# The mixing stage of a hybrid attention / gated-delta block: the odd chunk's inverse root is taken at the next chunk's exponentials, the first head is written out of the loop, and four smaller edits

## Chip, cores and metric

The kernel runs on one core of one Trainium2 chip. The time is device microseconds (us) of that core for one whole execution, the median over several runs. Its engines are TensorE (PE; its weight loads are PEld), VectorE (DVE), ScalarE (ACT), GpSimd (POOL) and SyncE (SP, which issues most of the DMAs). An engine executes its own instructions in order; the engines wait for each other by semaphores.

## What is computed

One layer of a streaming encoder over 2048 tokens of width 1024: projections, a mixing stage of two branches, a merge, cross attention, and a mixture of experts. The change lies in the mixing stage alone. Its two branches are, cut to what matters:

```
# branch A, 8 heads of 64 channels, query block i, key k
z = q @ k.T * scale;  mask = key_pos < q_pos
later = reverse_cumsum(log_sigmoid(-z) under mask), exclusive
a = exp(log_sigmoid(z) + later) under mask;   o_A = a @ v

# branch B, gated delta rule, 4 heads of 128 channels, chunk by chunk
a   = strict_lower(beta * (k @ k.T) * gamma);    gamma = exp(g_i - g_j), lower
rhs = beta * v - beta * exp(g) * (k @ S)         # as this kernel arranges it
vn  = inverse(I + a) @ rhs
o   = (q * exp(g)) @ S + lower((q @ k.T) * gamma) @ vn
S   = S * exp(g_last) + (k * exp(g_last - g)).T @ vn
o_B = o * rsqrt(mean(o * o) + eps) * dn_norm_g * silu(z_gate)
```

The mask of branch A is added to the scores as a matmul of the identity with a tile that holds -1e5 on and above the diagonal and 0 elsewhere.

## The kernel before

`phase_mix` interleaves both branches by an order that is written out by hand. Branch A runs head after head (`SB_HEADS` = 8). A head has `NS` = 40 steps: a step is one tile of 128 queries by up to 512 keys, in the order of `groups`; on the diagonal groups the tile is 128, 256, 384 and 512 wide in turn. In step n each engine works at its own distance ahead: PE issues `transposes(n+2)`, `values(n)`, a piece of branch B (`delta`), and `scores(n+9)`; ACT issues `high(n+1)` (the transposed tile, rounded), `weights(n+8)` (the two sigmoids `keep` and `sig`) and its `delta`; DVE issues `scan(n+7)`, `low_part(n+1)` (the remainder of the rounding) and its `delta`; POOL issues `weigh(n+6)` (`att` = `sig` times the scanned product) and its `delta`. The transposes of step n are in pairs of waits: at every fourth unit they wait for the `att` of step n+5, and always for the `low_part` of two units before.

Branch B has 16 chunks of 128 tokens, two for each head of branch A: an even one (c = 0) in steps 0 to 19, an odd one (c = 1) in steps 20 to 39. `delta(n % 20, n // 20)` places its parts. Step 0: PE makes k·k, q·k and the spread-out decays into three banks; ACT fills the tiles `X` and `XT` with the identity (`unit_ok`); DVE makes `E`, `gN`, `gT`. Step 1 (`GATE_AT`): ACT loads the table of Ln and Exp, takes three exponentials, and loads the sigmoid's table again. Steps 2 to 15: the inverse is built level by level; Y on even steps, P on odd ones. Step 8 (`R_AT`): DVE makes `rhs` from k·S. Steps 16 to 19: `vnew`, `S` and `o_raw`, the sum of squares (`OSS_AT` = 19, copied to `rB`).

The inverse root of `rB` (`inverse_root`: Ln, then Exp) is taken for an even chunk in step 21, behind the exponentials of the odd chunk; the output of the even chunk is then finished in step 24 (`OUT_AT` = 4: DVE multiplies `o_raw`, `gdn` and `rB` to `o_out`, POOL multiplies `zT` and stores). For an odd chunk all of this stands in step 39: a table load, Ln, Exp, DVE's `finish(1)`, POOL's `finish(1)`. At the start of a head `table.now = None` makes ACT load the sigmoid's table anew.

Heads 0 to 6 are iterations of a hardware loop on each engine (`Fori`), so there are six jumps back; head 7 is written out behind it. The inputs of the next head are split in parts during a head: `K_AT` and `Q_AT` give the step of each part (ACT rounds it; POOL for k and DVE for q make the remainder one step later).

## Time and profile before

| what | value |
|---|---|
| median of 3 runs | 3802.69 us (3802.51 to 3805.84) |
| profiled execution | 3804.87 us, span 3803.2 us |
| PE, DVE, ACT, POOL busy | 88%, 53%, 46%, 22% of the span |
| mixing stage | from about 1090 to about 2143 us of the span |
| table loads of ACT in it | 51, 1283 ns each |

The profile is of one execution. "Idle before" is the time that an engine stood still ahead of an instruction, with what ended it; "issue" there means that it waited for nothing that the profile shows. The columns are explained at the rows; the first of Rows 1 is an odd chunk alone, the second a head's edge with the even chunk behind it. The clock of TensorE has two levels, 1.2 and 2.4 GHz; PEclk is the granted one as a share of 2.4 GHz.

### The profile page before, as it was taken

How to read it: one execution, taken by the hardware profiler on the slowest of the kernel's cores; microseconds unless marked ns; L12 is line 12 of the kernel's file. 1: busy time of each engine (PE TensorE's matmuls, PEld its weight loads, DVE VectorE, ACT ScalarE, POOL GpSimd, SP SyncE). 2: the span in 40 equal slices, each digit the busy share in tenths (PEclk: the TensorE clock that was granted, in tenths of full speed). 3: DMA queues.
4: the chain of work that ended last, by engine and by line, in shares of the span. 5: the costliest groups of instructions: out<-in, count | busy, mean ns of one | idle time of the engine just before them, and what ended most of it. 6: DMA issues, size and time to landing. Idle time of an engine off the chain costs nothing. (4 is left out here: it accounts for less than half of the span.)

```text
span 3803.2 us, 49351 instructions
## 1 busy us (share of the span) xinstructions
PE 3351.7 (88%) x15712; PEld 2470.0 (65%) x15712; DVE 2028.3 (53%) x2846; ACT 1759.8 (46%) x3309; POOL 847.0 (22%) x779
## 2 busy tenths in 40 slices
PE   6999999999969888988898798988669999999990
PEld 5777888888858777777777544443256666666660
DVE  5454100000038888888888324344476766675756
ACT  4453100100136777677777312112246666665657
POOL 5111111111123444344433122011001111111110
PEclk9999999999989999999999899999779999999995
DMA  5212221222231121112110422021237776797958
GB/s 187 67 65 69 76 83 66 67 83 66 77 83 32 47 61 46 34 47 61 42 38 19 172 98 106 16 99 44 91 137 277 249 267 236 249 350 253 353 183 359
DMA packets 243116, 471.13 MB, mean 124 GB/s; under 512 B 25728, under 2 KB 104576, under 8 KB 234624
## 3 DMA queue, kind: packets, MB, share of 16 engines
q1 hardware_dynamic: 224224, 400.27, 31.4%
q0 software_dynamic: 18720, 68.54, 4.8%
q8 instruction: 111, 1.82, 0.2%
q14 instruction: 61, 0.50, 0.0%
HBM read 365.89 MB, written 102.89 MB: 123 GB/s over the span
## 5 line engine op out<-in xcount | busy, mean ns | idle before, releaser
L1075 POOL TENSOR_TENSOR C_att<-C_sig,C_prod 128x512 f32<-128x512 f32 (+2 forms) x320 | 338.0, 1062 | 513.9 <-DVE C_prod L1138 403.4
L351 PE MATMUL B_bank_acc<-h_h_hi,B_w_hi 128*128 128x512 f32 x1376 | 371.2, 392 | 0.0
L1244 DVE TENSOR_SCALAR C_nil<-all_const 128x128 fp32r<-128x128 f32 x1 | 0.7, 710 | 691.1 <-PEq L78 691.1
L351 PE MATMUL B_bank_acc<-h_h_hi,B_w_lo 128*128 128x512 f32 x1376 | 367.9, 389 | 0.0
L351 PE MATMUL B_bank_acc<-h_h_lo,B_w_hi 128*128 128x512 f32 x1376 | 367.8, 389 | 0.0
L2053 DVE SCALAR_TENSOR_TENSOR G_gl<-w_wg,G_gf,G_gh 128x512 fp32r<-128x512 f32 x360 | 243.2, 746 | 231.7 <-PE G_bank_g L2134 145.2
L508 ACT ACTIVATE B_cols_area<-B_bank_acc 128x512 f32<-128x512 f32 x128 | 66.1, 605 | 616.4 <-PE B_bank_acc L351 616.4
L2001 ACT ACTIVATE G_gh<-w_wg,G_gf 128x512 fp32r<-128x512 f32 x360 | 226.9, 711 | 199.6 <-PE G_bank_g L2130 104.9
L2161 PE MATMUL G_bank_y<-w_wd,G_aT 128*128 128x512 f32 x704 | 309.5, 592 | 0.0
L351 PEld LDWEIGHTS B_bank_acc<-h_h_hi,B_w_hi 128*128 128x128 f32 x1376 | 258.3, 188 | 57.0 <-issue 3.8
L351 PEld LDWEIGHTS B_bank_acc<-h_h_hi,B_w_lo 128*128 128x128 f32 x1376 | 258.3, 188 | 53.8
L351 PEld LDWEIGHTS B_bank_acc<-h_h_lo,B_w_hi 128*128 128x128 f32 x1376 | 258.3, 188 | 53.7
L1138 DVE TENSOR_TENSOR_SCAN C_prod<-C_keep,C_prod 128x513 f32<-128x513 f32 x192 | 287.2, 1497 | 3.3 <-ACT C_keep L930 3.0
L785 PE MATMUL C_bank_t<-all_const,C_att 128*128 128x128 f32 x1088 | 186.8, 289 | 111.8 <-DVE C_a_lo L1144 82.5
L785 PEld LDWEIGHTS C_bank_t<-all_const,C_att 128*128 128x128 f32 x1088 | 128.4, 145 | 180.7 <-DVE C_a_lo L1144 123.4
L2053 DVE SCALAR_TENSOR_TENSOR G_ul<-w_wu,G_gf,G_uh 128x512 fp32r<-128x512 f32 x360 | 242.9, 744 | 0.0
L1405 PE MATMUL E_bank_b<-E_oT_in,E_w_out 128*128 128x512 f32 x512 | 232.4, 605 | 0.7 <-issue 0.7
L2161 PEld LDWEIGHTS G_bank_y<-w_wd,G_aT 128*128 128x128 f32 x704 | 130.3, 190 | 147.5 <-issue 147.5
L2001 ACT ACTIVATE G_uh<-w_wu,G_gf 128x512 fp32r<-128x512 f32 x360 | 225.2, 716 | 0.0
L238 POOL CAST B_w_hi<-B_w 128x1024 fp32r<-128x1024 f32 x44 | 49.0, 1114 | 785.2 <-PE B_bank_acc L351 658.6
L1144 DVE TENSOR_TENSOR C_a_lo<-C_bank_t,C_a_hi 128x512 fp32r<-128x512 f32 (+1 forms) x320 | 187.6, 586 | 54.4 <-ACT C_a_hi L942 54.4
L930 ACT ACTIVATE C_keep<-C_bank_z 128x512 f32<-128x512 f32 (+2 forms) x320 | 173.5, 542 | 75.1 <-PE C_bank_z L774 57.9
(333 smaller groups left out, 6583.2 us busy)
## 6 DMA issues: line engine op xcount, KB each, us to landing
w_wg<-in_we_gate_dram SPq DMA_DIRECT2D x64, 1024.0 KB, 6.7
w_wu<-in_we_up_dram SPq DMA_DIRECT2D x64, 1024.0 KB, 7.3
w_wd<-in_we_down_dram SPq DMA_DIRECT2D x32, 2048.0 KB, 10.4
proj_d<-B_cols_area SPq DMA_DIRECT2D x44, 1024.0 KB, 4.4
B_w<-in_w_in_dram SPq DMA_DIRECT2D x44, 512.0 KB, 4.4
E_gates<-proj_d SPq DMA_DIRECT2D x16, 1024.0 KB, 8.2
H_y<-y_d SPq DMA_DIRECT2D x16, 1024.0 KB, 20.7
C_d_qkvT<-proj_d SPq DMA_DIRECT2D x16, 768.0 KB, 5.1
```

The source lines that it names most:

```text
L238: nc.gpsimd.tensor_copy(w_hi[s][:, :, :], w[:, :, :]).then_inc(w_hi_done, 1)
L351: last = nc.tensor.matmul(acc[s][j][:, :], x[s][:, k, :], y[:, k, j * BLK:(j + 1) * BLK], start=(k == 0 and n == 0), stop=(k == KD - 1 and ...
L508: nc.scalar.activation(stage[s][:, j * BLK:(j + 1) * BLK], acc[s][j][:, :], ACT.Copy if kind == SBG else kind).then_inc(staged[s], 1)
L785: last = nc.tensor.transpose(bt[u % NTB][:, m * P:(m + 1) * P], att[(u - k + m) % NATT][:, first + k * P:first + (k + 1) * P], ident)
L930: nc.scalar.activation(keep[s % NKEEP][:, BLK - w:BLK], bz[s % NZB][:, 0:w], ACT.Sigmoid, scale=-SB_DIM ** -0.5).then_inc(keep_done, 1)
L1075: nc.gpsimd.tensor_tensor(att[s % NATT][:, first:BLK], sig[s % NSIG][:, first:BLK], prod[s % NPROD][:, first + 1:BLK + 1], ALU.mult).then_ ...
L1138: nc.vector.tensor_tensor_scan(prod[s % NPROD][:, first:BLK + 1][:, ::-1], keys, keys, carry, ALU.mult, ALU.bypass).then_inc(scan_done, 1)
L1144: nc.vector.tensor_tensor(a_lo[u % NTB][:, q0:BLK], bt[u % NTB][:, q0:BLK], a_hi[u % NTB][:, q0:BLK].bitcast(F32), ALU.subtract).then_inc( ...
L1405: last = nc.tensor.matmul(b[br][:, :], w_out[:, br * HM + k, m * P:(m + 1) * P], oT_in[:, br * HM + k, :], start=(k == 0), stop=(k == HM - 1))
L2001: nc.scalar.activation(hi[:, k, :], w[:, k, :], ACT.Copy, scale=gf[:, k:k + 1]).then_inc(s["gh_ok" if hi is gh else "uh_ok"], 1)
L2053: nc.vector.scalar_tensor_tensor(lo[:, k, :], w[:, k, :], gf[:, k:k + 1], hi[:, k, :].bitcast(F32), ALU.mult, ALU.subtract).then_inc(lo_ok ...
L2161: last = nc.tensor.matmul(by[c][:, :], aT[:, k, :], wd[q][:, k, c * BLK:(c + 1) * BLK], start=(k == 0), stop=(k == KE - 1))
```

## The change

1. The odd chunk's root moves from step 39 to step 1 of the next head, behind that chunk's exponentials; DVE's and POOL's `finish` of it move to step 4 of the next head. The two table loads at the head's edge go. The last head's root and finish stand behind the last step. The semaphore of the stores is split in two, one for each chunk.
2. Head 0 is written out ahead of the loop, which now has 6 iterations.
3. `X` and `XT` are filled in step 18 of the chunk before (`UNIT_AT`), the first ones ahead of the first scores.
4. `rhs` is made by four `scalar_tensor_tensor` on one head each, from PSUM, `be` (now with its sign turned) and `vb`, in the place of two `tensor_tensor` on all four; PE waits for all four at `R_AT + 1`.
5. The mask is added with rounded (fp32r) copies of the identity and the mask tile, in the place of the float32 ones.
6. One part of k moves from step 20 to step 22.

```
-        K_AT, Q_AT = {8: 3, 20: 2, 28: 1, 34: 0}, {12: 3, 24: 2, 30: 1, 36: 0}
+        K_AT, Q_AT = {8: 3, 22: 2, 28: 1, 34: 0}, {12: 3, 24: 2, 30: 1, 36: 0}
...
+        TV_AT, R_AT, TK_AT, VN_AT, DS_AT, UNIT_AT, OSS_AT, OUT_AT = 6, 8, 10, 16, 17, 18, 19, 4
...
-                        last = nc.tensor.matmul(z[:, w - P:w], ident, neg, start=False, stop=True)
+                        last = nc.tensor.matmul(z[:, w - P:w], ident_r[:, :], neg_r[:, :], start=False, stop=True)
...
                             elif at == R_AT + 1:
-                                pe.wait_ge(s["Rb_ok"], now)
+                                pe.wait_ge(s["rhs_ok"], now * H)
...
-                    table.now = None
+                    table.now = None if first else SIGMOID_SET
...
-                        if at == 0:
-                            act.wait_ge(s["vn_mm"], before)
-                            for y in (X, XT):
-                                nc.scalar.activation(quad(y[:, :]), bc_mid(ident, H), ACT.Copy).then_inc(s["unit_ok"], 1)
+                        if at == UNIT_AT and (c == 0 or more):
+                            act.wait_ge(s["vn_mm"], now)
+                            unit_tiles()
...
-                            if c == 1:
+                            if not first or c == 1:
                                 inverse_root(before)
...
-                            if c == 1:
-                                table.use(LN_EXP_SET)
-                                inverse_root(now)
...
-                with act.Fori(0, SB_HEADS - 1) as head:
+                body(0, True, first=True)
+                with act.Fori(1, SB_HEADS - 1) as head:
                     body(head, True)
                 body(SB_HEADS - 1, False)
+                load_set(nc, LN_EXP_SET)
+                inverse_root(2 * SB_HEADS)
...
-                            v.tensor_tensor(quad(rhs[:, :]), quad(b3[:, :]), cols(be, c), ALU.mult).then_inc(s["Rb_ok"], 1)
-                            dve.wait_ge(s["Rb_ok"], now)
-                            v.tensor_tensor(rhs[:, :], vb[:, :], rhs[:, :], ALU.subtract).then_inc(s["rhs_ok"], 1)
+                            dve.wait_ge(s["vb_ok"], now)
+                            for h in range(H):
+                                v.scalar_tensor_tensor(hs(rhs, h), hs(b3, h), be[:, ds(head * (2 * H) + (c * H + h), 1)], hs(vb, h),
+                                                       ALU.mult, ALU.add).then_inc(s["rhs_ok"], 1)
...
-                        elif (at, c) == (OUT_AT, 1):
-                            finish(0)
-                        elif (at, c) == (OSS_AT, 1):
-                            finish(1)
+                        elif at == OUT_AT and (c == 1 or not first):
+                            finish(head, c)
```

On ACT the end of the looped head stood like this before, from step 38 on (`C_d_rB` is the tile `rB`, `C_o_low` the high half of an output block, L1061 the loop's jump):

```order
475 L942 ACTIVATE C_a_hi<-C_bank_t 128x128
477 L930 ACTIVATE C_keep<-C_bank_z 128x512
478 L934 ACTIVATE C_sig<-C_bank_z 128x512
483 L1024 ACTIVATE C_d_rB<-C_bank_b 128x512
484 L50 ACT_TABLE_LOAD
485 L967 ACTIVATE C_d_rB<-C_d_rB,all_eps 128x512
486 L969 ACTIVATE C_d_rB<-C_d_rB 128x512
487 L1043 ACTIVATE C_o_low<-C_bank_o 64x512
489 L1061 COMPARE_AND_BRANCH
```

and stands like this now:

```order
652 L946 ACTIVATE C_a_hi<-C_bank_t 128x128
654 L934 ACTIVATE C_keep<-C_bank_z 128x512
655 L938 ACTIVATE C_sig<-C_bank_z 128x512
656 L971 ACTIVATE C_d_X<-all_const 128x512
657 L971 ACTIVATE C_d_XT<-all_const 128x512
662 L1031 ACTIVATE C_d_rB<-C_bank_b 128x512
663 L1047 ACTIVATE C_o_low<-C_bank_o 64x512
665 L1067 COMPARE_AND_BRANCH
```

The load, Ln and Exp are gone from the end of the head, and the two fills have come into step 38. (Rows of `high`, `keep` and `sig` of step 39 are left out in both.)

On POOL the first steps of a looped head are now, `C_d_o_out` being the output tile of branch B (before, the row of the product and the DMA stood behind the last `C_att` of the head, and none of these rows between the `C_att`):

```order
83 L1107 COPY C_g_now<-all_glog 128x4
90 L1083 TENSOR_TENSOR C_att<-C_sig,C_prod 128x512
92 L1090 TENSOR_TENSOR C_d_o_out<-C_d_o_out,C_d_zT 128x512
94 L1093 DMA o_d<-C_d_o_out 128x4x128
96 L1083 TENSOR_TENSOR C_att<-C_sig,C_prod 128x512
```

The product and the store now stand in step 4, between the `att` of step 10 and that of step 11.

## Rows read from the trace of the kernel before

**Rows 1.** Stretch, us; busy (x count) of PE, PEld, DVE, ACT, POOL; PEclk, DMA, GB/s
```profile
1438.00:1500.00 62.00, 54.67 (x400) 48.03 (x399) 54.02 (x74) 45.16 (x97) 27.61 (x27) 1.00 0.10 27
1500.00:1567.00 67.00, 58.49 (x377) 50.04 (x377) 57.20 (x72) 48.56 (x95) 25.57 (x25) 0.90 0.27 64
```

**Rows 2.** Timeline of ACT, steps 19 to 22: start, duration, instruction [idle before]
```profile
1441.30 0.62 ACT L930 ACTIVATE C_keep<-C_bank_z 128x512 f32<-128x512 f32 x1
...
1450.22 0.71 ACT L967 ACTIVATE C_d_rB<-C_d_rB,all_eps 128x512 f32<-128x512 f32 x1
...
1453.39 0.49 ACT L930 ACTIVATE C_keep<-C_bank_z 128x384 f32<-128x384 f32 x1
```

**Rows 3.** Timeline of ACT, step 39 to step 2 over a jump back
```profile
1502.77 0.62 ACT L930 ACTIVATE C_keep<-C_bank_z 128x512 f32<-128x512 f32 x1
...
1504.39 1.28 ACT L50 ACT_TABLE_LOAD   x1
...
1507.09 0.60 ACT L1043 ACTIVATE C_o_low<-C_bank_o 64x512 f32<-64x512 f32 x1
1509.17 0.49 ACT L942 ACTIVATE C_a_hi<-C_bank_t 128x384 fp32r<-128x384 f32 x1 [1.49 <-issue]
...
1518.78 0.60 ACT L930 ACTIVATE C_keep<-C_bank_z 128x512 f32<-128x512 f32 x1
```

**Rows 4.** Timeline of PE, first over the same edge, then steps 19 and 20
```profile
1503.75 0.40 PE L772 MATMUL C_bank_z<-C_k_lo,C_q 128*128 128x512 f32 x1
...
1506.15 0.43 PE L785 MATMUL C_bank_t<-all_const,C_att 128*128 128x128 f32 x2 [2.01 <-issue]
...
1508.86 1.92 PE L817 MATMUL C_bank_b<-all_const,C_g_now 128*128 128x128 f32 x8
```
```profile
1443.37 1.95 PE L817 MATMUL C_bank_b<-C_d_qkvT 128*128 128x128 f32 x16
1445.15 1.06 PE L817 MATMUL C_bank_b<-all_const,C_g_now 128*128 128x128 f32 x8
```

**Rows 5.** Timeline, head 6 to 7, no jump back
```profile
2011.24 0.62 ACT L930 ACTIVATE C_keep<-C_bank_z 128x512 f32<-128x512 f32 x1
...
2025.78 0.60 ACT L930 ACTIVATE C_keep<-C_bank_z 128x512 f32<-128x512 f32 x1
```

**Rows 6.** Timeline of DVE, POOL and PE, steps 24 to 26
```profile
1458.88 0.74 DVE L1227 SCALAR_TENSOR_TENSOR C_d_o_out<-C_d_o_raw,C_gdn,C_d_rB 128x512 f32<-128x512 f32 x1
...
1459.80 2.09 POOL L1099 TENSOR_TENSOR C_d_o_out<-C_d_o_out,C_d_zT 128x512 f32<-128x512 f32 x1 [2.82 <-DVE C_d_o_out L1227]
...
1462.66 0.79 POOL L1101 DMA_DIRECT2D o_d<-C_d_o_out  x1 [0.77 <-POOL C_d_o_out L1099]
...
1464.63 0.33 PE L785 MATMUL C_bank_t<-all_const,C_att 128*128 128x128 f32 x1 [1.40 <-POOL C_att L1075]
```

**Rows 7.** Timeline of PE, mask matmul in step 9, 128-wide fp32r matmuls in step 38
```profile
1670.09 0.38 PE L774 MATMUL C_bank_z<-all_const 128*128 128x128 f32 x2
1670.31 0.49 PE L785 MATMUL C_bank_t<-all_const,C_att 128*128 128x128 f32 x3
```
```profile
1375.55 0.31 PE L798 MATMUL C_bank_o<-C_a_hi,C_v 128*128 128x128 f32 x1
...
1375.69 0.27 PE L799 MATMUL C_bank_o<-C_a_lo,C_v 128*128 128x128 f32 x1
```

**Rows 8.** DVE by line: duration ns min/median/max; then one timeline row
```profile
L1201 DVE TENSOR_TENSOR C_d_rhs<-C_bank_b,C_be x16: 690/691/693, 1155.9 to 2106.6; 128x512 f32<-128x512 f32 x16
L1203 DVE TENSOR_TENSOR C_d_rhs<-C_d_vb,C_d_rhs x16: 692/1092/1816, 1156.6 to 2107.4; 128x512 f32<-128x512 f32 x16
```
```profile
1452.72 1.12 DVE L1183 SCALAR_TENSOR_TENSOR C_d_A<-C_bank_b,C_nbeta,C_d_gN 128x128 f32<-128x128 f32 x4
```

**Rows 9.** Busy time by stretch, steps 4 and 5 of heads 3 and 4
```profile
1522.14:1531.96 9.82, 9.38 (x53) 8.49 (x54) 6.99 (x9) 4.18 (x9) 3.22 (x3) 0.70 0.09 16
1651.06:1658.46 7.40, 6.94 (x53) 6.11 (x54) 6.83 (x9) 4.20 (x10) 3.24 (x3) 1.00 0.07 16
```

More of the change, by code:

```diff
@@ L711, in z_in, with body @@
                 def z_in(head, c, cols):
-                    sp.wait_ge(s["o_done"], head * 2 + c)
+                    if not isinstance(head, int) or head + c > 0:
+                        sp.wait_ge(s["o_done"], head * 2 + c)
                     sp.dma_start(quad(zT[:, :]), proj_g[:, G_Z:G_Z + H, cols]).then_inc(s["z_in"], 16)
-                def body(head, more):
+                def body(head, more, first=False):
                     k_at, q_at, v_at = (ds(head + (2 * g + 1), 1) for g in (G_SBK, G_SBQ, G_SBV))
@@ L750, in _ @@
                 sp.dma_start(gdn[:, :], t["dn_norm_g"].rearrange("o p -> p o")).then_inc(s["gdn_in"], 16)
-                with sp.Fori(0, SB_HEADS - 1) as head:
+                body(0, True, first=True)
+                with sp.Fori(1, SB_HEADS - 1) as head:
                     body(head, True)
@@ L825, in _, with body @@
                 kT = lambda h: hs(qkvT, h, W)
-                def body(head, more):
+                def body(head, more, first=False):
                     def delta(at, c):
@@ L909, in _ @@
                 v_turned(0, 0)
+                pe.wait_ge(one_set, NKEEP + 3)
                 for n in range(-SCORES, 0):
@@ L914, in _ @@
                 pe.wait_ge(s["g_copied"], 2)
-                with pe.Fori(0, SB_HEADS - 1) as head:
+                body(0, True, first=True)
+                with pe.Fori(1, SB_HEADS - 1) as head:
                     body(head, True)
@@ L1082, in k_part, with body @@
                     nc.gpsimd.tensor_tensor(k2_lo[:, part], kf[:, part], k2_hi[:, part].bitcast(F32), ALU.subtract).then_inc(k_split, 1)
-                def body(head, more):
+                def body(head, more, first=False):
                     def delta(at, c):
@@ L1115, in _ @@
                     weigh(0, n + WEIGH)
-                with pool.Fori(0, SB_HEADS - 1) as head:
+                body(0, True, first=True)
+                with pool.Fori(1, SB_HEADS - 1) as head:
                     body(head, True)
                 body(SB_HEADS - 1, False)
-                pool.wait_ge(o_stored, 16 * NT)
+                finish(SB_HEADS, 0)
+                for c in range(2):
+                    pool.wait_ge(o_stored[c], 16 * SB_HEADS)
             @block.vector
@@ L1159, in v_part, with body @@
                                             ALU.subtract).then_inc(v_copied, 1)
-                def body(head, more):
+                def body(head, more, first=False):
                     def cols(ap, c):
@@ L1218, in delta @@
                             v.tensor_tensor(S[1 - c][:, :], Sdec[:, :], b2[:, :], ALU.add).then_inc(s["S_ok"], 1)
-                        elif (at, c) == (OUT_AT, 1):
-                            finish(0)
-                        elif (at, c) == (OSS_AT, 1):
-                            finish(1)
-                    def finish(c):
-                        dve.wait_ge(s["or_ok"], head * 2 + (c + 1))
-                        dve.wait_ge(o_stored, head * 32 + 16 * c)
-                        nc.vector.scalar_tensor_tensor(o_out[:, :], o_raw[:, :], gdn[:, 0:1], rB[:, :],
-                                                       ALU.mult, ALU.mult).then_inc(s["on_ok"], 1)
+                        elif at == OUT_AT and (c == 1 or not first):
+                            finish(head, c)
                     for n in range(NS):
@@ L1260, in _ @@
                 dve.wait_ge(s["g_exp"], 3)
-                nc.vector.tensor_tensor(be[:, :], beta, eg[:, :], ALU.mult).then_inc(s["g_dec"], 1)
                 nc.vector.tensor_scalar(nbeta[:, :], beta, -1.0, None, ALU.mult).then_inc(s["g_dec"], 1)
+                dve.wait_ge(s["g_dec"], 2)
+                nc.vector.tensor_tensor(be[:, :], nbeta[:, :], eg[:, :], ALU.mult).then_inc(s["g_dec"], 1)
                 dve.wait_ge(s["g_dec"], 3)
                 dve.wait_ge(s["gdn_in"], 16)
-                with dve.Fori(0, SB_HEADS - 1) as head:
+                body(0, True, first=True)
+                with dve.Fori(1, SB_HEADS - 1) as head:
                     body(head, True)
                 body(SB_HEADS - 1, False)
+                finish(SB_HEADS, 0)
 def phase_merge(nc, t):
```

40 lines of the change are left out of this document (26 added, 14 removed).

## The prediction

> **What bounds the kernel now.** I read the busy time by stretch first, to see who is the bottleneck inside the stage. The reader is to see in it that no engine is: PE is busy 54.67 of 62 us in an odd chunk and DVE 54.02, and the stretch with the head's edge is 5 us longer for the same kind of work, with a mean granted clock of 0.90 against 1.00 [rows 1]. Next the timelines of ACT and PE over two crossings from one chunk to the next, since the change works there: the one inside a head (steps 19 to 22) and the one between heads (step 39 to step 2). I measure a crossing from the start of `keep` in its first step to that in its last. Inside a head it takes 1453.39 - 1441.30 = 12.1 us, with the root taken in it [rows 2]. Between heads, with a jump back, it takes 1518.78 - 1502.77 = 16.0 us [rows 3]; the other five jumps back take 16.0 to 16.2. From head 6 to head 7, where there is no jump, it takes 2025.78 - 2011.24 = 14.5 us [rows 5]. So the edge is 2.4 to 3.9 us dearer than a crossing that has the form the change gives it.
>
> What fills the difference matters. PE ends its last scores of the head at 1504.15 (1503.75 + 0.40) and starts again at 1506.15, after 2.01 us in which it waited for nothing shown [rows 4]. ACT has the same kind of gap, 1.49 us, 1.48 us behind the end of `C_o_low` [rows 3]. PE's gap does not depend on ACT's table load: it begins before the load ends. Behind it PE's 24 matmul passes of k·k, q·k and the decays last until 1510.78, which is 4.4 us after 1506.42, where they start (the two transposes take 0.27 us before the next can start); inside a head the same take 1446.21 - 1443.37 = 2.8 us [rows 4]. That is the lower clock, after PE stood still. These two pieces, 2.0 and about 1.1 to 1.6 us, are the jump's and not the root's.
>
> **The change part by part.** I sum against the profiled execution's own 3804.87 us and then move the sum to the median of 3802.69.
>
> Root out of the edge. It takes two table loads of 1.28 us, Ln and Exp from the edge and adds Ln and Exp to step 1. Costed by whole crossings. Head 0 to head 1: no jump any more, since head 0 is written out. It was a crossing like the others, I take 16.1 us; it becomes like the one inside a head, 12.1, plus 0.3 because its `keep` and `sig` are 512 wide where steps 20 to 22 have 128 to 384: -3.7. Head 6 to 7: 14.5 to 12.4, -2.1. The five jumps back that are left: 12.1 + 2.0 + 1.1 = 15.2 for 16.0, -0.8 each, -4.0 together. The bounds of one of them are 0 (PE's chain of gap, decays and DVE's `E`, `gN`, `gT` sets all) and -3.6 (the gap hides behind nothing and closes, 12.4). I take -0.8, as PE is already late when ACT's root would be.
>
> The finish in step 4. The work that leaves step 39 comes back in a packed place. In step 24, where an even chunk's output is finished now, POOL waits for DVE, multiplies for 2.09 us, waits 0.77, issues the DMA in 0.79, and only then makes the `att` on which the transposes of step 26 wait: PE stands still for 1.40 us [rows 6]. Steps 4 to 6 have the same phase (the transposes there want the `att` that is behind the finish). POOL's product, its wait for itself and the DMA all count: 3.65 us of POOL. Nothing else in POOL's queue hides them. Cost: 1.3 us by seven heads, +8.9 (I take off 0.1 of the 1.40, as DVE makes a part of q in step 25 and nothing in step 5). The bounds are 0 and 1.4 each. Ahead of it, in step 39, DVE's wait for the root goes; that is inside the crossings above.
>
> The Trainium skill, in "Runtime: NRT & Kernel Launch", section on instruction fetch mechanics, says that a taken branch to a page outside the window makes the engine fetch it before it goes on. By that rule the jump's gap is not the root's doing, and five stay; without it the five edges would give up to 3.6 us each in the place of 0.8. The trace agrees: 2.01 us at a jump and none at the edge without one.
>
> The mask. 128 mask matmuls (16 in a head). One now is two passes that hold PE from 1670.09 to 1670.31, 0.22 us [rows 7]. One rounded pass of 128 columns holds it 0.14 us (1375.55 to 1375.69) [rows 7], or 0.11 if it is as one of the two now. So 0.08 to 0.11 us are saved each, 10 to 14 us of PE in all. It counts only where PE is what the others wait for; its steps are 7 to 10, 19 to 22, 27 to 30 and 31 to 34. From 27 to 30 DVE is nearly as late as PE. I take six tenths of 12.5: -7.5. The bounds are 0 and -14.
>
> `rhs`. DVE spent 0.69 and then 0.69 to 1.82 us [rows 8]; four instructions like L1183's, 1.12 us together [rows 8], take their place: 0.7 us saved in even chunks, 1.4 in odd ones. The cover: PE does its own scores, transposes and values before it wants DVE again, and it now waits for all four at step 9, 0.4 us later than for the first of two. The bounds are +6 (0.4 each of 16 times) and -17 (all that DVE saves). I take -1.5, near nothing, since PE is the busier in this place.
>
> "SBUF — State Buffer" of the Trainium skill, on the shared port pair, says that a VectorE instruction with two SBUF inputs and a GpSimd one that reads SBUF block each other for a whole instruction. The trace shows it, 1.82 us for 0.69 where POOL works on k. By the rule the new four (one input in PSUM) are not stretched, and the sum stands; were they stretched by the same 1.1 us, this term would be about 0.
>
> The lower clock behind the edge. Steps 4 and 5 took 9.82 us with a clock of 0.70 in head 3, and 7.40 at 1.00 in head 4 [rows 9]; that is 2.4 us more, and one other head shows 2.0. With less idling in front the clock may be back in time in both: I take half of 4.4, -2.2.
>
> At nothing, nearly: the fills of `X` and `XT`. In step 18 ACT has them while PE does the sums; in step 20 they were hidden behind PE's decays, at an edge they are in the crossings. One part of k two steps later: ACT is catching up there, +0.3 in all. Before the first scores ACT has the first fills, while DVE is still at q: +0.3. At the end the last finish comes behind `C_o_low`: +0.6. If the cover of the fills in step 18 were gone they would cost 15 times two copies like the 0.60 us of `C_o_low` [rows 3], 18 us.
>
> Sum: -3.7 - 2.1 - 4.0 + 8.9 - 7.5 - 1.5 - 2.2 + 1.2 = -10.9. From 3804.87 that is 3794.0; from the median, 3791.8. I say 3792.
>
> **The rivals.** (a) The finish in step 4 is hidden. For it: PE in steps 4 to 6 is packed, so POOL may be just early enough, and the `att` of even chunks are not held by a part of q. Against: 1.40 us in every odd chunk. Then -19.8: 3783.
>
> (b) Rounding the mask gives nothing, because the weight load beside it, or DVE and ACT, set the pace. For it: DVE is as busy as PE [rows 1]. Against: PE runs on without idling there [rows 7]. Then -3.4: 3799.
>
> (c) The other side, slower: the clock. The 1.4 us of idling in step 6, a few us behind the jump's 2.0, leaves PE at 1.2 GHz through the packed steps of every head. Price: 2.4 us each [rows 9], seven times 16.8, and the 2.2 of above are lost: +8.1, 3811. It decides from about 2.4 us a head on. Against it: the same idling of step 26 has a granted clock of 1.00 around it [rows 1].
>
> **How the numbers follow.** About 0.2%, 7.6 us, is what a measurement tells from no change: 3795.1 to 3810.3 is "the same". Forecast 0.45, (a) 0.25, (b) 0.20, (c) 0.10. The forecast's own range is 3786 to 3799; 0.30 of its 0.45 lies below 3795. Faster: 0.30 + 0.25 + 0.01 = 0.56. Same: 0.15 + 0.17 + 0.04 = 0.36. Slower: 0.02 + 0.06 = 0.08. The range leaves out (c) and the far part of (a): 3778 to 3804.
>
> **What would show it.** The crossings: about 12.4 from head 0 to 1 and from 6 to 7, 15.2 at the five jumps, with PE's 2 us gap still there. PE idle before the transposes of step 6 by POOL's `att`, 1.3 us seven times. The mask's group on PE 0.11 to 0.14 us instead of 0.22. L1203 gone and four in its place, 1.1 us together. 14 table loads fewer. The forecast is wrong if PE does not wait in step 6, if the gap at the jump closes, or if the clock behind the edge is low in all heads.

## The result, and the profile after

The changed kernel takes 3812.27 us (median of 10 runs, 3806.16 to 3814.86), the kernel before 3804.4 on the same chip (10 runs, 3801.04 to 3805.84): a ratio of 1.0022, 95% interval 1.0014 to 1.003. It is slower by 0.2%, where I had forecast 0.3% faster; 3812 lies above my range. The profiled execution took 3811.79 us with a span of 3810.1; the stage took 1061.3 us for 1055.9 before, and the rest of the span is 1.4 us longer.

To find where it went I cut both traces at every start of `keep`, which gives each step a length, and added the steps by the edit that touches them (the first row runs from DVE's `C_nil` to the `keep` that step 0 issues, the last from the last `keep` to the next stage's first load; the sums are of unrounded values):

| steps | before, us | after | difference | my forecast |
|---|---|---|---|---|
| up to the first step | 34.2 | 34.9 | +0.7 | +0.3 |
| 39, 0, 1: the edges | 122.7 | 106.9 | -15.8 | -9.8 |
| 4 to 6: finish of the odd chunk, clock | 94.7 | 97.4 | +2.7 | +6.7 |
| 18, 38: the fills | 21.5 | 37.1 | **+15.6** | 0 |
| 22, 24 to 28: the part of k | 152.9 | 162.5 | **+9.7** | +0.3 |
| 7, 8, 19 to 21, 31 to 36: the mask | 247.8 | 240.4 | -7.4 | -7.5 |
| 9, 10, 29, 30: `rhs` | 108.8 | 109.5 | +0.7 | -1.5 |
| all others | 241.6 | 240.4 | -1.2 | 0 |
| tail | 31.7 | 32.3 | +0.7 | +0.6 |
| sum | 1055.9 | 1061.3 | +5.5 | -10.9 |

The edges gave more than forecast, and the run `fills_0` below shows that 10 of their 15.8 us came with the fills, which left them, and not with the root. What failed stood in my list of things that cost "nothing, nearly". The timeline of ACT after, steps 18 and 19 (start, duration, instruction):

```profile
1309.34 0.60 ACT L938 ACTIVATE C_sig<-C_bank_z 128x512 f32<-128x512 f32 x1
1309.81 0.64 ACT L971 ACTIVATE C_d_X<-all_const 128x512 f32<-128x512 f32 x1
1310.33 0.64 ACT L971 ACTIVATE C_d_XT<-all_const 128x512 f32<-128x512 f32 x1
1310.85 0.61 ACT L946 ACTIVATE C_a_hi<-C_bank_t 128x512 fp32r<-128x512 f32 x1
```

and DVE, then PE, behind it:

```profile
1311.49 0.69 DVE L1155 TENSOR_TENSOR C_a_lo<-C_bank_t,C_a_hi 128x512 fp32r<-128x512 f32 x1 [0.72 <-ACT C_a_hi L946]
```
```profile
1310.01 1.07 PE L896 MATMUL C_bank_b<-C_d_o_sq,all_const 128*128 128x512 f32 x2
1312.24 0.66 PE L787 MATMUL C_bank_t<-all_const,C_att 128*128 128x128 f32 x4 [0.88 <-DVE C_a_lo L1155]
```

ACT runs back to back here: it had waited for the sums that it copies to `o_raw` and is catching up. The fills stand in front of `a_hi`; DVE's remainder waits for `a_hi`, and PE's transposes for the remainder. The two fills put `a_hi` off from 1309.81 to 1310.85, which is 1.04 us in each of 15 steps. I had looked at what PE does in step 18 (the sums of squares, L896) and called that cover; but those sums do not wait for that `a_hi`. PE does them and its scores beside the fills, and then stands still for 0.88 us all the same.

The part of k does the same in step 22, and more. The timelines of DVE and of POOL after, then of DVE in the run `k_20`, which puts the part back:

```profile
1324.64 2.01 DVE L1149 TENSOR_TENSOR_SCAN C_prod<-C_keep 128x385 f32<-128x385 f32 x1
```
```profile
1324.52 1.32 POOL L1099 TENSOR_TENSOR C_k_lo<-C_kf,C_k_hi 128x512 fp32r<-128x512 f32 x1 [3.31 <-ACT C_k_hi L952]
```
```profile
1323.32 1.01 DVE L1149 TENSOR_TENSOR_SCAN C_prod<-C_keep 128x385 f32<-128x385 f32 x1
```

ACT's copy makes step 22 half a us longer (1.76 for 1.23), and POOL's remainder, which follows it, now runs beside DVE's scan: 2.01 us for 1.01. The transposes behind it wait 2.58 us for 1.58. In each of the seven heads one such scan takes 2.0 us in the changed kernel, and none does before. (The Trainium skill, "SBUF — State Buffer", on the shared port pair, has a VectorE instruction with both inputs in SBUF and a GpSimd one that reads SBUF block each other for whole instructions. The scan reads `keep` for both of its inputs, and this trace agrees: 2.01 us for 1.01.)

The edge at a jump back, PE after, to be set beside [rows 4]:

```profile
1504.97 0.43 PE L787 MATMUL C_bank_t<-all_const,C_att 128*128 128x128 f32 x2 [2.08 <-issue]
1505.23 2.00 PE L819 MATMUL C_bank_b<-C_d_qkvT 128*128 128x128 f32 x16
1507.77 1.16 PE L819 MATMUL C_bank_b<-all_const,C_g_now 128*128 128x128 f32 x8 [0.54 <-issue]
```

The 2 us are still there, and there is now a second stop, 0.54 us here and 0 to 1.16 at the others, in which PE waits for nothing either. The seven crossings are 12.05, 15.26, 14.41, 15.06, 15.24, 14.45 and 12.11 us (before, [rows 3, 5], 16.0 to 16.2 and 14.5; forecast 12.4, 15.2, 12.4). Table loads went from 73 to 59 in the program.

Steps 4 to 6 of heads 1 to 3 (stretch; busy of PE, PEld, DVE, ACT, POOL; clock; DMA):

```profile
1262.77:1275.75 12.98, 12.98 (x79) 11.51 (x79) 10.45 (x13) 7.43 (x17) 6.45 (x6) 0.79 0.30 83
1392.36:1404.54 12.18, 10.67 (x79) 8.97 (x78) 11.72 (x13) 7.43 (x18) 6.46 (x6) 1.00 0.29 87
1520.30:1532.56 12.26, 12.26 (x79) 10.80 (x79) 10.44 (x13) 7.44 (x17) 6.46 (x6) 0.84 0.32 86
```

They take 12.2 to 12.4 us in heads 2 to 6, 11.9 in head 7 and 13.0 in head 1; before, 11.0 to 11.5 in heads 2 and 4 to 7, and 13.0 and 13.6 in heads 1 and 3 ([rows 9] has steps 4 and 5 of two of them). Against the heads that had the full clock that is about the 1.3 us that I forecast. But PE waits for POOL's `att` (1.39 us) in head 2 alone. In the six others PE is busy for all but 0.05 us at most; its granted clock is 0.79 to 0.87, and the slower PE arrives when `att` is ready.

The mask's matmul is one pass, and what follows it starts 0.11 us later (before, 0.22 for two, [rows 7]); that is the better of the two values that I had allowed. And `rhs` is four instructions (PE's timeline, then DVE's):

```profile
1664.15 0.28 PE L776 MATMUL C_bank_z<-C_neg_r,C_ident_r 128*128 128x128 f32 x1
1664.26 0.62 PE L787 MATMUL C_bank_t<-all_const,C_att 128*128 128x128 f32 x4
```
```profile
1280.30 1.13 DVE L1221 SCALAR_TENSOR_TENSOR C_d_rhs<-C_bank_b,C_be,C_d_vb 128x128 f32<-128x128 f32 x4 [0.50 <-PE C_bank_b L819]
```

### The profile page after: what moved, and what is told of

Read it like the earlier page. It is cut to its first block and busy times, and to the rows that moved or that the text cites. A ratio compares the mean times of both kernels' runs of the same rounds, so it can differ in the third digit from the quotient of the medians.

```text
span 3810.1 us, 48815 instructions
## 1 busy us (share of the span) xinstructions
PE 3348.2 (88%) x15584; PEld 2459.5 (65%) x15584; DVE 2015.0 (53%) x2880; ACT 1741.0 (46%) x3295; POOL 850.9 (22%) x779
## 5 line engine op out<-in xcount | busy, mean ns | idle before, releaser
L1149 DVE TENSOR_TENSOR_SCAN C_prod<-C_keep,C_prod 128x513 f32<-128x513 f32 x192 | 272.7, 1421 | 3.0 <-ACT C_keep L934 2.9
```

The costliest lines, as they stand in the source:

```text
L1149: nc.vector.tensor_tensor_scan(prod[s % NPROD][:, first:BLK + 1][:, ::-1], keys, keys, carry, ALU.mult, ALU.bypass).then_inc(scan_done, 1)
```

## Experiments

Each ran beside the kernel before on one chip; the ratio is to it, with its 95% interval. Where a text says how far a run is from the changed kernel, it takes the difference of the medians, 3812.27 for the changed one, though not all ran on one chip: the medians of the kernel before were 3804.2 to 3806.9 there. The lengths of steps are from each run's one profiled execution.

### The edits that I had put at nothing

`fills_17`: the fills ahead of ACT's wait for `o_raw`.

```
-                        if at == UNIT_AT and (c == 0 or more):
-                            act.wait_ge(s["vn_mm"], now)
-                            unit_tiles()
+                        if at == DS_AT and (c == 0 or more):
+                            unit_tiles()
```

> Changed kernel with the fills of X and XT in step 17, ahead of ACT's wait for the sums of o, instead of in step 18; all else as changed. Theory F (the fills lengthen step 18, where ACT is behind and has no cover): step 18 falls back from 2.47 to about 1.43 us in all 15 places, the stage gets about 15 us shorter and the kernel is about 8 us faster than before the change (ratio near 0.998). Rival P (what was lost is the finish in step 4 and the clock behind it): step 18 may shorten, but a later step gives the time back, and the ratio stays near 1.002.

3801.2 us, ratio 0.9991 (0.9982 to 1.0): 11 us under the changed kernel. Steps 18 and 38 are back at 21.5 us in all; 5.7 us of the gain are given back at the edges (112.6 for 106.9), where PE's own work sets the next limit: from head 0 to head 1 `a_hi` comes 1.04 us earlier than in the changed kernel, and the transposes only 0.54. So the fills cost what theory F says, and a third of it comes back elsewhere, as the rival has it.

`fills_0`: the fills in steps 0 and 20, as before the change.

```
-                        if at == UNIT_AT and (c == 0 or more):
-                            act.wait_ge(s["vn_mm"], now)
+                        if at == 0:
+                            act.wait_ge(s["vn_mm"], before)
                             unit_tiles()
```

> Changed kernel with the fills back in steps 0 and 20, as before the change; all else as changed. Theory F: step 18 back to 1.43 us, step 20 back from 3.13 to at most 3.5, so about 10 to 15 us are won back, ratio 0.998 to 0.9995. Rival P: ratio stays near 1.002.

3805.69 us, 1.0005 (0.9996 to 1.0014), 6.6 under the changed kernel where I had expected 10 to 15: steps 18 and 38 are at 21.5 us, but the edges take 117.2 for 106.9, as the fills stand in them. The crossings are now 12.5 and 12.6 us at the edges without a jump and 15.7 to 16.6 at the five jumps, where the kernel before has 16.0 to 16.2. So at a jump the root's move by itself gives nothing that can be seen in the crossing.

`k_20`:

```
-        K_AT, ... = {8: 3, 22: 2, 28: 1, 34: 0}
+        K_AT, ... = {8: 3, 20: 2, 28: 1, 34: 0}
```

> Changed kernel with the part of k in step 20 again. Theory F says that ACT is as far behind in step 22 as in step 18, so the 0.52 us of the rounding copy in step 22 are paid in full there (1.75 against 1.23 us), and again 0.5 us in step 24, in seven heads: 3.5 to 7 us faster than the changed kernel, ratio near 1.0008. Rival: hidden, ratio stays near 1.002.

3803.16 us, 0.9994 (0.9985 to 1.0003): 9 us under the changed kernel, for a forecast of a few tenths in the prediction and of 3.5 to 7 here, which had ACT's copy but not DVE's longer scan. Steps 22 and 24 to 28 are at 152.2 us again (before 152.9). So both costs are shown, each by taking its edit away.

`pool_6`: POOL's product and store two steps later.

```
-                        elif at == OUT_AT and (c == 1 or not first):
+                        elif at == OUT_AT + 2 and (c == 1 or not first):
```

> Changed kernel with POOL's product and store of the output in step 6 and 26 instead of 4 and 24 (DVE's part stays). The transposes that wait for att come four steps apart, and in step 6 they have just passed. If PE's idle time before the transposes of steps 6 and 26 is POOL's block, it goes: 1.2 us by 7 even and 8 odd places, up to 18 us faster than the changed kernel, ratio near 0.998. If the block only moves to the transposes of step 10, nothing is won, ratio near 1.002.

3807.7 us, 1.0006 (0.9997 to 1.0015). That is neither the 18 us nor the nothing that I had allowed for. PE waits for POOL in no step 6, but the clock stays at 0.79 to 0.86 there and steps 4 to 6 take 98.5 us for 97.4. The 4.6 us under the changed kernel are in steps 22 to 28 (155.6 for 162.5), the even chunk's place, where the forecast had no term for them; the two intervals just overlap.

`root_back`: the odd chunk's root and finish in step 39 again (DVE's and POOL's `finish` likewise).

```
-                    table.now = None if first else SIGMOID_SET
+                    table.now = None
...
-                            if not first or c == 1:
+                            if c == 1:
                                 inverse_root(before)
...
+                            if c == 1:
+                                table.use(LN_EXP_SET)
+                                inverse_root(now)
```

> Changed kernel with the root and the finish of the odd chunk in step 39 again (table loads, Ln, Exp, both finishes), all else as changed. By the crossings of the changed kernel's profile (12.1, five of 14.4 to 15.3, 12.1 us against 16.2, 16.0 to 16.2, 14.5) the root's move gave about 13 us and the finish in step 4 took back about 8. Forecast: 0 to 8 us slower than the changed kernel, ratio 1.002 to 1.0043. Rival P (the moved finish and the clock behind it are the loss): this is faster than the changed kernel, ratio under 1.0015.

3818.36 us, 1.0036 (1.0022 to 1.0049), 6 us over the changed kernel by the medians and 4.7 in the span of the profiled executions; its interval and the changed kernel's overlap. So root and finish moved together are worth 5 to 6 us. In the steps: 3.3 us at the edges and 6.7 in step 3, and 2.8 the other way in steps 4 to 6. With the finish gone from there, steps 4 to 6 take 11.4 us in four of the heads 1 to 7, at a clock of 0.98 to 1.00, 11.9 in head 7, and 13.2 and 12.8 in heads 3 and 5, at 0.81 and 0.84. Head 1:

```profile
1263.38:1274.79 11.41, 10.71 (x79) 9.33 (x80) 10.83 (x14) 7.38 (x18) 4.38 (x4) 1.00 0.26 63
```

`rhs_two`: `rhs` by two instructions on all heads.

```
-                            for h in range(H):
-                                v.scalar_tensor_tensor(hs(rhs, h), hs(b3, h), ...)
+                            v.tensor_tensor(quad(rhs[:, :]), quad(b3[:, :]), cols(be, c), ALU.mult).then_inc(s["Rb_ok"], 1)
+                            dve.wait_ge(s["Rb_ok"], now)
+                            v.tensor_tensor(rhs[:, :], vb[:, :], rhs[:, :], ALU.add).then_inc(s["rhs_ok"], 1)
```

> Changed kernel with rhs made by two instructions on all four heads. Steps 9 and 29 became 0.26 and 0.20 us longer in the changed kernel and step 30 0.4 shorter, so I expect no clear difference, within 3 us of the changed kernel, ratio 1.0015 to 1.003. If the four instructions relieve DVE where it is waited for, it is over 4 us slower.

3814.65 us, 1.0028 (1.0018 to 1.0037): 2.4 us over the changed kernel, not told apart from nothing; its steps 9, 10, 29 and 30 take 1.1 us more.

### Two results that did not fit

`mask_f32`: the mask's matmul with float32 operands again.

```
-  ... nc.tensor.matmul(z[:, w - P:w], ident_r[:, :], neg_r[:, :], ...)
+  ... nc.tensor.matmul(z[:, w - P:w], ident, neg, ...)
```

> Changed kernel with the float32 mask matmuls. If rounding the mask bears on the time at all as forecast, this is 5 to 10 us slower than the changed kernel (ratio near 1.004); if DVE and ACT set the pace in those steps, it stays near 1.002.

3843.43 us, 1.0103 (1.0088 to 1.0119): 31 us for something that frees 14 us of PE at most.

`head0_out`: the kernel before with nothing changed but head 0 written out, on every engine.

```
-                with pe.Fori(0, SB_HEADS - 1) as head:
+                body(0, True)
+                with pe.Fori(1, SB_HEADS - 1) as head:
```

> The kernel before with only head 0 written out ahead of the loop. One jump back less: the crossing from head 0 to head 1 falls from 16.2 to the 14.5 of the one from head 6 to 7, 1.7 us faster, ratio 0.9995. If the written-out code costs instruction fetches elsewhere, it is slower than before, ratio over 1.0005.

3815.84 us, 1.0033 (1.0021 to 1.0044): 11.7 us over the kernel before on the same chip, for one jump less. Most of the difference between both and their partners stands at one place, the edges over a jump (crossings of 18.5 to 19.6 us). PE in `mask_f32`, then in `head0_out`:

```profile
1510.86 0.40 PE L774 MATMUL C_bank_z<-C_k_lo,C_q 128*128 128x512 f32 x1
1516.17 0.69 PE L787 MATMUL C_bank_t<-all_const,C_att 128*128 128x128 f32 x2 [4.91 <-DVE C_a_lo L1155]
1516.65 3.62 PE L819 MATMUL C_bank_b<-C_d_qkvT 128*128 128x128 f32 x16
```
```profile
1502.05 0.40 PE L774 MATMUL C_bank_z<-C_k_lo,C_q 128*128 128x512 f32 x1
1507.53 0.69 PE L787 MATMUL C_bank_t<-all_const,C_att 128*128 128x128 f32 x2 [5.09 <-issue]
1508.02 3.62 PE L819 MATMUL C_bank_b<-C_d_qkvT 128*128 128x128 f32 x16
```

PE stops 4.8 to 5.6 us at each jump in both, and the 16 matmuls behind it take 3.62 us for 2.00. (The first row names DVE's `a_lo` as releaser, but that ended at 1515.48; the rest up to 1516.17 has no releaser.) These two kernels have one thing in common that neither `before` nor the changed one has: PE's instructions up to and in the loop are the same in number and kind, one head of float32 masks written out ahead of a loop of them. So the theory: **where the loop's code stands decides how long PE stops at the jump back.** The rival: it is the written-out head, or the work around the jump.

### Moving code and nothing else

The edit puts copies of one tiny matmul, whose result the next overwrites, at the start of the stage, where PE waits for loads; a copy is 4 instructions of PE.

```
+                for _ in range(26):
+                    nc.tensor.matmul(b3[:, 0:NT * H], inc, glog, start=True, stop=True)
                 nc.tensor.matmul(b3[:, 0:NT * H], inc, glog, start=True, stop=True)
```

`shift_before`, 26 copies in the kernel before:

> The kernel before, with nothing changed but 26 more copies of one tiny matmul (the 128x64 product of L907, whose result the next one overwrites) at the start of the stage, where TensorE waits for loads anyway. They are 104 more instructions of TensorE ahead of the loop over heads, so all that follows stands 104 instructions further on. Theory A (where the loop's code stands sets the gap at each jump back): two kernels whose loop starts about 101 instructions off from the kernel before (modulo 256; counted from 773 matmuls, 773 weight loads and 91 register and branch instructions in a head) restarted TensorE 5.1 to 5.6 us behind its last scores where the kernel before takes 2.0 to 2.35 us. So here too the gap is 5.0 to 5.6 us at all six jumps, and the time is 12 to 20 us above the kernel before. Rival B (the longer gap comes from the first head being written out, or from the work that stands around the jump): the gap stays at 2.0 to 2.35 us and the time within 3 us of the kernel before.

3804.52 us, 0.9998 (0.9989 to 1.0007). Neither: PE's stop is gone, and the time is the same.

```profile
1506.04 0.40 PE L772 MATMUL C_bank_z<-C_k_lo,C_q 128*128 128x512 f32 x1
1506.46 0.44 PE L785 MATMUL C_bank_t<-all_const,C_att 128*128 128x128 f32 x2
```

The crossings go only from 16.1 to 15.9 us: with the root in step 39, ACT holds the edge and hides PE's 2 us.

`head0_shift`, 40 copies in `head0_out`:

> The kernel before with the first head written out, as in the run head0_out (3815.8 us, gap 5.1 us at each of five jumps), and 40 copies of the tiny matmul ahead of the loop, which move it on by 160 instructions more, to within some 5 of where the kernel before has it modulo 256. Theory A: the gap is back at 2.0 to 2.4 us, and the time comes to 3800 to 3804, some 14 us under head0_out. Rival B: the gap stays at 5.1 us and the time at 3815 or more.

3806.94 us, 1.0001 (0.9992 to 1.001), with stops of 1.9 to 2.3 us, as theory A has it: 9 us back by the medians (I had expected some 14), by code that does nothing.

`shift_8` and `shift_15`, 8 and 15 copies in the changed kernel:

> The changed kernel with nothing changed but 8 more copies of the tiny matmul ahead of the loop over heads, 32 instructions of TensorE. Theory A2 (the place of the loop's first and last instruction within blocks of 256 instructions sets the gap; the numbers seen are 2.0 us for a start at 0 from the kernel before, 0 for 104, 5.3 for 101 twice, 2.0 for 69 and for 5): this puts the start at 101 again, with a loop 32 instructions shorter than in the two kernels that had 5.3. It expects a gap of 4.5 to 5.6 us at the five jumps and 3825 to 3840 us. Rival (the gap is that of the kernel's total length or of its other engines): 2.0 to 2.3 us as in the changed kernel, 3812.

> The changed kernel with 15 more copies of the tiny matmul ahead of the loop, 60 instructions, which puts its start at 129. Theory A2: like the kernel before with 26 copies, whose gap was gone (PE went on 0.02 us behind its last scores, where it had stood for 2.0). The root is out of the edge in the changed kernel, so nothing else fills it: the five crossings of 14.4 to 15.3 us come to 12.1 to 12.6, and the time to 3797 to 3801. Rival: the gap stays, or the crossing is held by ScalarE's own gap: 3806 or more.

3828.16 us, 1.0054 (1.004 to 1.0068), and 3795.86 us, 0.9975 (0.9964 to 0.9985). The two differ by seven tiny matmuls that nobody waits for, and by 32 us. PE in `shift_8`, then in `shift_15`:

```profile
1512.60 0.43 PE L787 MATMUL C_bank_t<-all_const,C_att 128*128 128x128 f32 x2 [2.02 <-issue]
1512.87 0.37 PE L819 MATMUL C_bank_b<-C_d_qkvT 128*128 128x128 f32 x1
1515.95 3.36 PE L819 MATMUL C_bank_b<-C_d_qkvT 128*128 128x128 f32 x14 [2.71 <-issue]
```
```profile
1498.15 0.44 PE L787 MATMUL C_bank_t<-all_const,C_att 128*128 128x128 f32 x2 [0.57 <-DVE C_a_lo L1157]
1498.43 1.96 PE L819 MATMUL C_bank_b<-C_d_qkvT 128*128 128x128 f32 x16
1500.22 1.06 PE L819 MATMUL C_bank_b<-all_const,C_g_now 128*128 128x128 f32 x8
```

In `shift_8` the stop is in two pieces, 2.0 and 2.7 us, the second a few instructions into the loop; in `shift_15` only a wait for DVE is left, and all seven crossings are 12.05 to 12.11. The clock over 11 us, from 1.6 us ahead of the restart in `shift_8`, then from 1.2 us ahead of it in `shift_15`:

```profile
1511.00:1522.00 11.00, 6.69 (x29) 6.25 (x30) 3.04 (x5) 2.89 (x6) 1.47 (x3) 0.69 0.65 144
```
```profile
1497.00:1508.00 11.00, 7.21 (x46) 5.40 (x44) 8.89 (x11) 9.58 (x18) 3.88 (x4) 0.92 0.55 121
```

Steps 4 to 6 keep a lower clock even so; head 3 of `shift_15`, where PE does not stand still:

```profile
1512.66:1524.84 12.18, 12.18 (x79) 10.79 (x79) 10.45 (x13) 7.43 (x17) 6.47 (x6) 0.84 0.32 87
```

`mask_f32_shift`, `mask_f32` with 40 copies:

> The changed kernel with the mask in f32 again, as in the run mask_f32 (3843.4 us, gap 5.3 us), and 40 copies of the tiny matmul ahead of the loop, which put its start where head0_shift has it, with a gap of 2.0. Theory A2: the mask's rounding is worth what I had put it at or near it, 8 to 14 us, and the rest of the 31 us is the gap: 3820 to 3826. Rival (rounding the mask itself is worth 31 us, by TensorE's clock): 3840 or more.

3815.57 us, 1.0023 (1.0013 to 1.0033), with stops of 2.0 to 2.2 us. I had expected 3820 to 3826. Of the 31 us 28 were the longer stop and what follows from it (by the medians, on two chips; 25.9 in the steps), and some 3 are left for the mask by the medians. Against the changed kernel its edges are 1.8 us better (105.1 for 106.9) and its mask steps 5.9 us worse (246.3 for 240.4).

`mask_only`: the kernel before with the rounded mask.

> The kernel before with the mask's identity and constant rounded and nothing else (two copies of VectorE at the start of the stage go with it). The comparison of the changed kernel with mask_f32_shift puts the mask by itself at 3.3 us by the times and at 8.4 us when the difference of their crossings (98.6 against 93.5 us over seven edges) is taken out. So 3796 to 3800 here. The loop is shorter by 32 instructions than in the kernel before and starts at the same place, so by the block rule TensorE's stop at the jump back also goes (its last instruction falls before the next block's start), which the kernel before hides behind ScalarE's root: the run with 26 copies showed no gain from that. Rival (the rounded mask is worth nothing in the old order, where DVE is as late): 3803 or more.

3803.17 us, 0.999 (0.998 to 1.0). I had expected 3796 to 3800, and the median is the rival's 3803, on a chip where the kernel before took 3806.94. But its mask steps took 241.9 us for 247.8, the same 5.9 us. The other part of the expectation missed too: the stop did not go, it is 3.2 to 3.4 us long, hidden behind ACT as the 2.0 were.

### What is left when the losses are taken out

`three`: `fills_17`, `k_20` and `pool_6` together.

> The changed kernel with the three edits together that measured lower alone: fills of X and XT in step 17 ahead of ScalarE's wait (3801.2 alone), the part of k back in step 20 (3803.2 alone), GpSimd's product and store two steps later (3807.7 alone, 4.6 us under the changed kernel). If they add up: 11.1 + 9.1 + 4.6 us under 3812.3, so 3787. If the first two partly give back the same lateness of ScalarE, as both put it later than VectorE, 3790 to 3797. TensorE's loop stands as in the changed kernel, so the gap at a jump stays at 2.0 to 2.3 us.

3790.18 us, 0.996 (0.9946 to 0.9974), at the lower end of the second range.

`no_jumps`: the changed kernel with all eight heads written out.

```
-                with pe.Fori(1, SB_HEADS - 1) as head:
+                for head in range(1, SB_HEADS - 1):
```

> The changed kernel with all eight heads written out, so that no engine jumps back in this stage. Theory A (a jump costs TensorE its gap of 2.0 us and the low clock behind it, and the step 0 that takes 4.4 to 5.4 us takes 2.7 as at the edges of heads 0 and 1 and of 6 and 7): the five crossings of 14.4 to 15.3 us become 12.1, 14 us in all, and the time is 3798. Rival: fetching that much code in a straight line costs as much as the jumps did, or the clock falls elsewhere: 3808 or more.

3794.76 us, 0.997 (0.9958 to 0.9982), the same as `shift_15`, with crossings of 12.11.

`three_15`: `three` with 15 copies.

> The run three (3790.2 us; fills in step 17, part of k in step 20, GpSimd's product two steps later) with the 15 copies ahead of the loop. Its five crossings at a jump are 15.5 to 16.7 us with the gap of 2.0 and 12.6 without a jump. If the gap goes, 5 times 2.9 to 3.4 us are saved: 3774 to 3778. If ScalarE's own gap of 1.5 us at the jump holds the crossing there, 3780 to 3786.

3773.36 us (3772.54 to 3775.38), 0.9914 (0.9901 to 0.9928). It beats both kernels, by 34 us on its chip and by 39. ACT still stops 1.3 us at the jump, and the crossing (12.55) is no longer than the one without a jump (12.6):

```profile
1493.79 0.49 ACT L948 ACTIVATE C_a_hi<-C_bank_t 128x384 fp32r<-128x384 f32 x1 [1.34 <-issue]
```

`three_no_jumps`: `three` with all heads written out.

> The run three with all eight heads written out, beside three_15 (3773.4 us), which keeps the five jumps but has no stop of TensorE at them. The crossings of three_15 (12.55 us) are already those of the edges without a jump (12.5 to 12.6), so nothing should be left to gain: 3771 to 3776 if a jump without TensorE's stop is free; 3765 or less if the jumps of the other four engines (ScalarE still stops 1.3 us at each) cost something that the crossings don't show; 3780 or more if the longer code costs something elsewhere.

3777.55 us, 0.9921 (0.9908 to 0.9935). The medians are 4 us apart the other way round, with overlapping intervals; the mixing stage takes 1024.1 us in both traces. So in this stage a jump on which PE does not stop costs nothing that can be seen.

The same parts of the stage in the runs that settle the matter, us:

| steps | before | changed | `fills_17` | `k_20` | `shift_8` | `shift_15` | `three_15` |
|---|---|---|---|---|---|---|---|
| 39, 0, 1 | 122.7 | 106.9 | 112.6 | 109.7 | 128.2 | 93.0 | 96.2 |
| 4 to 6 | 94.7 | 97.4 | 98.4 | 97.7 | 99.8 | 98.8 | 99.4 |
| 18, 38 | 21.5 | 37.1 | 21.5 | 37.1 | 37.1 | 37.1 | 21.5 |
| 22, 24 to 28 | 152.9 | 162.5 | 160.9 | 152.2 | 159.4 | 161.1 | 147.8 |
| stage | 1055.9 | 1061.3 | 1052.3 | 1053.6 | 1081.2 | 1047.1 | 1024.1 |

## Why the prediction was wrong

The step that failed is the one I wrote as "At nothing, nearly: the fills of `X` and `XT`. In step 18 ACT has them while PE does the sums", with "one part of k two steps later: ACT is catching up there, +0.3 in all". What the runs showed in its place: ACT is behind in these steps, PE's sums cover nothing, and the two edits cost 15.6 and 9.7 us in the trace, 11 and 9 by the runs that take them away. I had even priced the first nearly rightly, "if the cover of the fills in step 18 were gone they would cost 15 times two copies like the 0.60 us of `C_o_low` [rows 3], 18 us", and then gave that case no chance of its own: it is in no rival and not in the range. With the two as measured my sum is -10.9 + 15.6 + 9.4 = +14.1, and slower; the kernel came out at +7.9 by the medians because the edges and steps 4 to 6 did better than I had said. At the edges that is the same edit's other side: the fills that cost 15.6 us in steps 18 and 38 freed 10.3 at the edges (117.2 for 106.9), so that against the old place of the fills their move lost 6.6 us by the medians. My rival (c) had 3811, but for another reason.

The others, by my own steps:

- Root out of the edge, -9.8: each crossing is near its forecast (12.05, on average 14.9, and 12.1, for 12.4, 15.2 and 12.4; the rest of the 15.8 is head 0's own first steps, without the fills), but at the jumps that is in part luck. With the fills left there (`fills_0`) the jumps take 15.7 to 16.6 us for the forecast 15.2, which is about my bound of no gain at a jump; the two edges without a jump keep theirs, 12.5 and 12.6. `root_back` puts root and finish together at 5 to 6 us, where my two terms left a gain of 0.9. What I got wrong besides is the 2.0 us at a jump as a constant of the jump. It is 0, 2.0, 3.3 or 5 us by where the code stands. The changed kernel happened to be at 2.0, at three of the five jumps with a second stop; the 16 us that either way was off from there (`shift_8`, `shift_15`) were in no bound of mine.
- The finish in step 4, +1.3 a head (seven times that is 9.1, not the 8.9 of the sum): the size was right against the heads at full clock (12.2 for 11.0), the mechanism in one head of seven. In the six others it was the clock, as in rival (c), at half of its price. But the cause that (c) gave did not hold: PE does not idle in step 6 there, and in `shift_15`, where the stop at the jump is gone, steps 4 to 6 have a clock of 0.83 to 0.87 in five of seven heads (the two others wait 1.38 and 1.44 us for `att`, as forecast). The lower clock comes with the finish in step 4, as `root_back` shows (0.98 to 1.00 in five of seven heads without it); what in the finish brings it stays open. So the -2.2 for the clock "behind the edge" was wrong: over the seven heads the clock is low in six, where before it was in two, and steps 4 to 6 of them take 4.1 us more, for the forecast 8.9 - 2.2 = 6.7.
- The mask, -7.5: right in direction; 7.4 us between the traces, but 5.9 in the pairs of before with `mask_only` and of the changed kernel with `mask_f32_shift`. The other 1.5 stand in step 20 and are gone again in `fills_17` (241.9 us), so they belong to the place of the fills. By the medians `mask_only` gives 3.8 us with an interval from 7.6 to 0, so the size rests on the steps.
- `rhs`, -1.5: 2.4 by `rhs_two`, 1.1 in that run's steps, and 0.7 the other way between before and after; not settled.
- First fills +0.3 and tail +0.6: +0.7 and +0.7.

The sentence on instruction fetch in the Trainium skill ("Runtime: NRT & Kernel Launch", instruction fetch mechanics), that a taken branch out of the window makes the engine fetch first, I used to take the gap as the jump's and to keep five of them. The trace of before agreed; the runs narrow it: in `shift_15` PE jumps back over 1682 instructions without a stop. That it is a matter of fetching is shown by the queue that brings PE's code. These are its lines on the pages of before, `shift_before`, the changed kernel and `shift_15` (packets, MB, share):

```profile
q8 instruction: 111, 1.82, 0.2%
q8 instruction: 57, 0.93, 0.1%
q8 instruction: 108, 1.77, 0.2%
q8 instruction: 63, 1.03, 0.1%
```

A packet is 16 KB (1.82 MB by 111). Without the stop there are 54 fewer for six jumps and 45 fewer for five, nine for each; between 1371 and 2000 us of `shift_15` this queue brings none at all. So in the kernels without a stop the loop's code is not fetched again.

The same section of the Trainium skill gives TensorE's instruction memory as 2048 instructions, filled in blocks of 256, which are 16 KB; the packets here agree. The traces have a record for every instruction of PE, those for registers and semaphores too: 1714 in a looped head with the float32 mask, 1682 with the rounded one, and 82 fewer in a head that is written out. With the loop's start in the kernel before as 0, its place within 256 instructions is:

| kernels | start, end | blocks | stop at a jump, us |
|---|---|---|---|
| before, `head0_shift`, `mask_f32_shift` | 0, 178 | 8 | 1.9 to 2.4 |
| `mask_only` | 248, 138 | 8 | 3.2 to 3.4 |
| changed, `fills_17`, `three` | 56, 202 | 8 | 2.0 to 2.5, then 0 to 1.4 |
| `shift_8` | 88, 234 | 8 | 2.0 to 2.3, then 2.4 to 2.7 |
| `head0_out`, `mask_f32` | 96, 18 | 8 | 4.8 to 5.6 |
| `shift_before` | 104, 26 | 7 | 0.02 |
| `shift_15`, `three_15` | 116, 6 | 7 | 0.02 (in `shift_15` 0.57 for DVE) |

The blocks are counted with an edge between two of them at 97. The second stops give that place: they come one instruction behind the loop's first in `head0_out`, 9 behind it in `shift_8` and 41 in the changed kernel, and 96 + 1, 88 + 9 and 56 + 41 are all 97. (In `head0_out` the two stops run into one in the rows.) With it every loop that touches eight blocks stops PE and every one that touches seven does not, which a memory of eight blocks with one of them being filled ahead would explain. That the place decides is shown, as five sets of kernels differ in it alone; the rule of seven and eight fits all thirteen kernels but was found behind them, and no run tested it. When I placed the copies I had counted otherwise, without the semaphore instructions and with a written-out head as long as a looped one; so the expectations have other places, and that `shift_15` landed without a stop was luck. What decides between 2.0 us and the 3.3 of `mask_only` stays open.

## What to carry to other kernels

An instruction that moves onto an engine which is catching up behind a wait can cost its whole turn at every pass, as each fill did here (0.52 us); cover counts only if it stands behind what the next engine waits for, so ask what is queued behind the new instruction and who wants it, and follow the moved step's other half onto its own engine. Where a kernel loops over a long body, look for "issue" behind the jump, see on the page whether the instruction queue's packets grow with the jumps, and measure two or three placements of the same code before crediting or blaming an edit that also changes its length. When a sentence of the working says what something costs "if the cover is gone", that case needs a chance.

## What the hardware showed that I had not expected

PE's stop at a jump back of nearly the same loop took 0.02, 2.0, 3.3 and 5.1 us by the place of its code, and where it took 0.02 the loop's code was not fetched again (111 packets of the instruction queue became 57). With the root out of the edge the crossing was 12.1 us without a stop. With one stop of 2.0 to 2.3 us it was 13.5 where the 16 matmuls behind it still took 2.0 us (four jumps of `mask_f32_shift`), and 15.2 where they took 2.7 to 3.3, at a lower clock (its fifth, and two of the changed kernel); with 4.6 to 4.9 us in two pieces it was 17.8 to 19.4. So each us of stop cost 0.7 to 1.6, and whether the clock fell behind it counted as much as its length. A scan of 385 columns on DVE took 1.01 us alone and 2.01 beside a 1.32 us subtraction of POOL on SBUF.
